# An MLP on unnormalised rows with the spread root applied to its products, and expert rounds that end with a lone whole pass

## What was changed

The norm stage and the splitting stage go. Beside the residual product ScalarE squares each finished tile of x and rounds x times the gain, VectorE makes the remainder, GpSimd adds up the squares, and four one-column matmuls sum them per token. In the first tile of the MLP the root and its reciprocal are made per token, put on diagonals and spread over the partitions by TensorE. Each gate product is multiplied with it by VectorE on its way out of PSUM into SBUF, and the tap and the convolution read it there; GpSimd multiplies the GELU with it ahead of the up product's factor. In the experts, the count of rounds is taken as if 2 of the 64-seat units and one pass stood outside of it, and after the last full round a whole pass follows alone.

```diff
@@ -96,7 +96,7 @@
     count = np.broadcast_to(np.arange((T // P + 1) * P, dtype=np.float32), (P, (T // P + 1) * P))
     token = index + P * np.arange(T // P, dtype=np.float32)[None, :]
     limits = np.broadcast_to(SEATS * np.arange(8, dtype=np.float32), (P, 8))
-    steps = np.broadcast_to(np.concatenate([4 * np.arange(32), 3 * np.arange(32)]).astype(np.float32), (P, 64))
+    steps = np.broadcast_to(np.concatenate([4 * np.arange(32) + 2, 3 * np.arange(32) + 1]).astype(np.float32), (P, 64))
     turns = TOP * token - T * TOP - TOP * np.arange(T // P, dtype=np.float32)[None, :]
     lists = np.concatenate([before, count, index, limits, steps, -1 - index, token - T, turns],
                            axis=1).astype(np.float32)
...
@@ -1095,17 +1045,14 @@
                 ada = Modulation(prog, merged, cond, 0, ADA_MERGE, 2)
                 y = [prog.sb(merged, name, [P, DK, T], R32) for name in ("y_hi", "y_lo")]
                 merge_branches(prog, ring, at["merge"], h, oT, y, 3, ada)
-                residual_product(prog, ring, at["w_out"], y, xT, ada=ada, x_loaded=x_loaded)
+                residual_product(prog, ring, at["w_out"], y, xT, ada=ada, x_loaded=x_loaded,
+                                 norm=(oT[:, 2, 0:3, :], norm_ffn, ffn_sums, *h))
                 ada.finish(prog, mod, ada_small)
         with ExitStack() as ffn:
-            h = split_pair(prog, ffn)
-            with ExitStack() as whole:
-                hT = prog.sb(whole, "hT_ffn", [P, DK, T])
-                norm_model(prog, xT, norm_ffn, hT)
-                split_tiles(prog, hT, *h)
+            spread = prog.sb(ffn, "spread", [P, T])
             ada = Modulation(prog, ffn, cond, ADA_MERGE, ADA * LAYERS, 3)
             for part in range(2):
-                conv_ffn(prog, ring, at, part, h, xT, conv_w, conv_b, ada)
+                conv_ffn(prog, ring, at, part, h, xT, conv_w, conv_b, ada, ffn_sums, spread)
             ada.finish(prog, mod, ada_small)
         with prog.stage("none") as (block, s):
             @block.sync
...
@@ -1516,13 +1463,33 @@
             w = ring.slot(c0 + m // 4, DK, 512)[:, :, (m % 4) * P:(m % 4 + 1) * P]
             pieces += [(c0 + m // 4, w[:, 0:4, :], False), (c0 + m // 4, w[:, 4:8, :], m % 4 == 3)]
         split = Split(prog, ctx, ring, pieces)
-        with prog.stage(*Split.SEMS, "added") as (block, s):
+        if norm:
+            squares, gain, sums, h_hi, h_lo = norm
+            totals = prog.ps(ctx, "totals", [P, 2, T])
+        with prog.stage(*Split.SEMS, "added", "squared", "gathered", "x_rounded", "totals_ready", "first_half") as (block, s):
             @block.sync
             def _(sp):
                 ring.run_ahead(sp, c0 + 2)
+            if norm:
+                @block.gpsimd
+                def _(pool):
+                    pool.wait_ge(s["squared"], 1)
+                    for m in range(1, DK - 1):
+                        pool.wait_ge(s["squared"], m + 1)
+                        if m >= 2:
+                            pool.wait_ge(s["gathered"], m - 1)
+                        pool.tensor_tensor(squares[:, 2, :], squares[:, 2, :], squares[:, m % 2, :],
+                                           ALU.add).then_inc(s["gathered"], 1)
+
             @block.tensor
             def _(pe):
+                def sum_squares(i, source):
+                    for t in range(TT):
+                        last = pe.matmul(totals[:, i, t:t + 1], source[:, t * P:(t + 1) * P], prog.ones[:, 0:1], start=True,
+                                         stop=True)
+                    last.then_inc(s["totals_ready"], 1)
+
                 for m in range(DK):
                     if m >= 4:
                         pe.wait_ge(s["added"], m - 3)
...
@@ -1530,13 +1497,34 @@
                         split.product(pe, s, 2 * m + half, banks[:, m % 4, :], *y, 4 * half, half == 0, half == 1)
                     if ada:
                         ada.sum_columns(pe, ADA_B + ADA_C * (m - 1))
+                if norm:
+                    pe.wait_ge(s["gathered"], DK - 2)
+                    sum_squares(0, squares[:, 2, :])
+                    pe.wait_ge(s["squared"], DK)
+                    sum_squares(1, squares[:, 1, :])
             @block.scalar
             def _(act):
+                def square(m):
+                    act.wait_ge(s["added"], m + 1)
+                    if m >= 3:
+                        act.wait_ge(s["gathered"], m - 2)
+                    act.activation(squares[:, m % 2 if m else 2, :], xT[:, m, :], ACT.Square).then_inc(s["squared"], 1)
+
+                def round_x(m):
+                    act.activation(h_hi[:, m, :], xT[:, m, :], ACT.Copy, scale=gain[:, m:m + 1]).then_inc(s["x_rounded"], 1)
+
                 for i in range(2 * DK):
                     if ada and i % 2 == 0:
                         ada.load(act, ADA_B + ADA_C * (i // 2 - 1))
                     split.round(act, s, i)
+                    if norm and i % 2 == 1 and i >= 5:
+                        square((i - 5) // 2)
+                        round_x((i - 5) // 2)
+                if norm:
+                    for m in (DK - 2, DK - 1):
+                        square(m)
+                        round_x(m)
             @block.vector
             def _(dve):
...
@@ -1546,6 +1534,11 @@
                     dve.scalar_tensor_tensor(out=xT[:, m, :], in0=banks[:, m % 4, :], scalar=scale, in1=xT[:, m, :],
                                              op0=ALU.mult, op1=ALU.add).then_inc(s["added"], 1)
+                def rest_of_x(m):
+                    dve.wait_ge(s["x_rounded"], m + 1)
+                    dve.scalar_tensor_tensor(out=h_lo[:, m, :], in0=xT[:, m, :], scalar=gain[:, m:m + 1],
+                                             in1=h_hi[:, m, :].bitcast(F32), op0=ALU.mult, op1=ALU.subtract)
+
                 if x_loaded is not None:
                     dve.wait_ge(x_loaded, 16)
                 for m in range(DK):
...
@@ -1553,12 +1546,23 @@
                     split.rest(dve, s, 2 * m + 1)
                     if m >= 1:
                         add(m - 1)
+                    if norm and m >= 3:
+                        rest_of_x(m - 3)
                     if ada:
                         ada.add_rows(dve, ADA_C)
                 add(DK - 1)
-
-
-def conv_ffn(prog, ring, at, part, h, xT, conv_w, conv_b, ada):
+                if norm:
+                    for m in (DK - 3, DK - 2):
+                        rest_of_x(m)
+                    dve.wait_ge(s["totals_ready"], 1)
+                    dve.tensor_copy(sums[:, 0, :], totals[:, 0, 0:TT]).then_inc(s["first_half"], 1)
+                    rest_of_x(DK - 1)
+                    dve.wait_ge(s["first_half"], 1)
+                    dve.wait_ge(s["totals_ready"], 2)
+                    dve.tensor_tensor(sums[:, 0, :], sums[:, 0, :], totals[:, 1, 0:TT], ALU.add)
+
+
+def conv_ffn(prog, ring, at, part, h, xT, conv_w, conv_b, ada, sums, spread):
     nc = prog.nc
...
@@ -1583,11 +1592,21 @@
                     pieces += [(c0 + m // 2, w[:, 0:4, :], False),
                                (c0 + m // 2, w[:, 4:8, :], (m % 2 == 1 or m == FH - 1) and j == 1)]
             split = Split(prog, up, ring, pieces)
-            with prog.stage(*Split.SEMS, "tap_ready", "conv_ready", "gelu_ready", "hid_ready", "hid_rounded",
-                            "rest_ready", "step") as (block, s):
+            with prog.stage(*Split.SEMS, "gate_ready", "tap_ready", "conv_ready", "gelu_ready", "scaled", "hid_ready",
+                            "hid_rounded", "rest_ready", "step", "root_ready", "rstd_ready", "diagonal_ready", "spread_made",
+                            "spread_ready") as (block, s):
                 @block.sync
                 def _(sp):
                     ring.run_ahead(sp, c0 + (FH + 1) // 2)
+
+                @block.gpsimd
+                def _(pool):
+                    if opens:
+                        pool.wait_ge(s["spread_ready"], 1)
+                    for m in range(FH):
+                        pool.wait_ge(s["gelu_ready"], m + 1)
+                        pool.tensor_tensor(taps[:, m % 2, :], taps[:, m % 2, :], spread[:, :],
+                                           ALU.mult).then_inc(s["scaled"], 1)
                 @block.tensor
                 def _(pe):
...
@@ -1595,19 +1614,25 @@
                         for j, bank in enumerate((gate_ps, up_ps)):
                             if m >= 2:
-                                pe.wait_ge(s["conv_ready"] if j == 0 else s["hid_ready"], m - 1)
+                                pe.wait_ge(s["gate_ready"] if j == 0 else s["hid_ready"], m - 1)
                             for half in range(2):
                                 split.product(pe, s, 4 * m + 2 * j + half, bank[:, m % 2, :], h_hi, h_lo, 4 * half,
                                               half == 0, half == 1)
+                            if opens and m == 0 and j == 0:
```

(82 more changed lines are left out.)

## What the kernel has to compute

```python
def first_block(...):
    ...
    x = x + (gates * proj).sum(axis=2) @ w_out[l]
    x = x + conv_ffn(rms_norm(x, norm_ffn[l]), w_gate[l], w_up[l], conv_w[l], conv_b[l], w_down[l])

def rms_norm(x, g):
    return x * rsqrt(mean(x * x, axis=-1) + 1e-6) * g

# conv_ffn: gelu(causal conv over 3 tokens of (h @ w_gate), plus conv_b) * (h @ w_up), then @ w_down

def moe_ffn(h, ...):
    ...   # scores, top 8 experts of each token
    hb = silu(xb @ w_gate[e]) * (xb @ w_up[e])      # for the tokens xb of each expert e
    return (hb @ w_down[e]) * ws[:, None]           # then summed over each token's experts, plus a shared expert
```

## The kernel as it stood

| | |
|---|---|
| median of 3 runs | 3582.48 us |
| profiled execution | 3583.85 us, its span 3582.0 us |
| TensorE busy (share of the span) | 3209.9 us (90%) |
| VectorE, ScalarE, GpSimd busy | 1600.9, 982.4, 218.7 us |
| mean DMA rate | 210 GB/s |
| expert passes (two layers) | 94, with 141 loads each of gate, up and down matrices, 1024.0 KB each |
| last scatter issued, first and second layer | 2322.39 us, 3495.0 us |
| product of PSUM and SBUF on VectorE, 128x512 (line 1656) | 687 ns |
| GpSimd in 3513 to 3582 us | 16.77 us in 6 operations on 128x1024 |

### Profiler output for the unedited kernel

How to read it: one execution, slowest core, us unless ns; L and a number is a source line. 1 busy time by engine, 2 the same in 40 slices (tenths; PEclk the granted TensorE clock), 3 DMA queues, 4 the chain that set the end, 5 groups by cost and what they waited for, 6 DMA issues and landing times. The chain is left out here.

```text
span 3582.0 us, 46492 instructions
## 1 busy us (share of the span) xinstructions
PE 3209.9 (90%) x14500; PEld 2064.1 (58%) x14501; DVE 1600.9 (45%) x4106; ACT 982.4 (27%) x2061; POOL 218.7 (6%) x212
## 2 busy tenths in 40 slices
PE   7898999979999898988999999879899799998995
PEld 5655668857777656864444444366587544444444
DVE  2385456656656355444323323264633433323235
ACT  4274342323233244321111111133532211111110
POOL 0000000000000000000111111100000011111111
PEclk9698999989999999988999999979999799999997
DMA  5201116634544301315999999761031389999985
GB/s 203 72 2 48 42 51 193 203 124 145 186 159 133 125 21 42 118 36 211 412 399 403 402 400 396 309 262 51 17 97 56 150 359 403 409 400 397 393 348 223
DMA packets 287451, 752.36 MB, mean 210 GB/s; under 512 B 25743, under 2 KB 167265, under 8 KB 230984
## 3 DMA queue, kind: packets, MB, share of 16 engines
q1 hardware_dynamic: 234312, 632.62, 46.5%
q0 software_dynamic: 27648, 67.51, 4.8%
q10 hardware_dynamic: 25344, 50.33, 4.2%
HBM read 724.85 MB, written 58.72 MB: 219 GB/s over the span
## 5 line engine op out<-in xcount | busy, mean ns | idle before, releaser
L2739 PE MATMUL up_ps<-experts,x_turned 128*64 128x512 f32 (+1 forms) x2256 | 703.7, 629 | 92.1 <-DMA experts<-in_w_up_dram 72.6
L2739 PEld LDWEIGHTS up_ps<-experts,x_turned 128*64 128x64 f32 (+1 forms) x2256 | 270.1, 162 | 454.2 <-issue 441.2
L289 DVE TENSOR_TENSOR pieces_lo<-weights,pieces_hi 128x512 fp32r<-128x512 f32 (+1 forms) x468 | 316.1, 684 | 459.5 <-ACT pieces_hi L283 458.8
L283 ACT CAST pieces_hi<-weights 128x512 fp32r<-128x512 f32 (+1 forms) x468 | 284.3, 614 | 581.5 <-PE gate_ps L301 163.2
L2763 PE MATMUL y_ps<-experts,hid_turned 128*64 128x512 f32 (+1 forms) x1128 | 345.6, 601 | 1.6 <-ACT hid_turned L2819 1.6
L2886 DVE TENSOR_TENSOR hid_seats<-up_ps,gated 128x256 f32<-128x256 f32 x94 | 57.5, 611 | 578.8 <-ACT gated L2812 578.8
L299 PE MATMUL gate_ps<-h_hi,pieces_hi 128*128 128x512 f32 x624 | 248.9, 399 | 31.9 <-DVE pieces_lo L289 31.9
L2812 ACT ACTIVATE gated<-up_ps 128x256 f32<-128x256 f32 x94 | 36.1, 384 | 773.8 <-PE up_ps L2739 773.8
L301 PE MATMUL gate_ps<-h_hi,pieces_lo 128*128 128x512 f32 x624 | 245.9, 394 | 0.0
L300 PE MATMUL gate_ps<-h_lo,pieces_hi 128*128 128x512 f32 x624 | 245.7, 394 | 0.0
L2763 PEld LDWEIGHTS y_ps<-experts,hid_turned 128*64 128x64 f32 (+1 forms) x1128 | 117.4, 154 | 222.3 <-issue 222.3
(11 more groups left out here) (441 smaller groups left out, 5047.2 us busy)
## 6 DMA issues: line engine op xcount, KB each, us to landing
experts<-in_w_gate_dram SPq DMA_DIRECT2D x141, 1024.0 KB, 7.3
experts<-in_w_up_dram SPq DMA_DIRECT2D x141, 1024.0 KB, 12.0
experts<-in_w_down_dram SPq DMA_DIRECT2D x141, 1024.0 KB, 15.9
ada_weights<-in_w_ada_dram ACTq DMA_DIRECT2D x48, 1024.0 KB, 5.2
rows_sb<-results SPq DMA_DIRECT2D x16, 2048.0 KB, 23.4
weights<-in_w_in_dram SPq DMA_DIRECT2D x57, 512.0 KB, 4.3
weights<-in_w_in_dram SPq DMA_DIRECT2D x12, 2048.0 KB, 11.0
weights<-in_w_out_dram SPq DMA_DIRECT2D x6, 2048.0 KB, 8.1
```

Source lines behind the costliest of these rows:

```text
L283: act.copy(self.like(view, self.hi[:, i % self.BUFFERS, :, :]), view).then_inc(s["hi_ready"], 1)
L289: dve.tensor_tensor(lo, view, hi.bitcast(F32), ALU.subtract).then_inc(s["lo_ready"], 1)
L2739: made = pe.matmul(up_ps[part, b, :].rearrange("p (h n) -> p h n", h=2), xT[:, b, k, part], experts.up(b + i)[:, :, k, :], start=(k == 0), ...
```

## Measured

The kernel needs nearly the same time, 0.44% less.

The changed kernel takes 3565.12 us in the median (3555.86 to 3577.05, 7 runs) beside 3581.55 us of the kernel before; the ratio is 0.9956, 95% interval 0.9942 to 0.997. It is faster, by about 16 us and not by 34.

| stretch | before | after | difference |
|---|---|---|---|
| first residual product to first up product of the MLP | 87.2 us | 64.8 us | -22.4 |
| first up product to last down product of the MLP | 383.4 us | 411.4 us | +28.0 |
| experts, first layer: first scatter to first read of the results | 641.7 us | 629.5 us | -12.2 |
| experts, second layer: last residual product to last scatter | 720.5 us | 706.7 us | -13.8 |

The account below looks back on a forecast made before the run. TensorE was taken to set the pace, fed by VectorE in one stretch and by weight transfers in the other. Gains of about 1 us in norm and MLP and 33 us in the experts gave 3548 us, range 3536 to 3561.

Parts of the forecast that it names:

- GpSimd's product of GELU and spread root: End of each MLP half: scaling 0.7 us and this product, estimated 1.4 us, stand in line, so 2.2 us twice.
- The norm stages: Before the first MLP product: about 24 us of norm and splitting go, about 2.3 us stay, gain about 22 us.
- longer first tile: First tile of the MLP: it waits about 3 us for the spread root.
- The ends of the two MLP parts: End of each MLP half: the scaling and a GpSimd product in line cost 2.2 us, twice.
- The scaling in VectorE's chain: Each of 20 MLP tiles: scaling ahead of the tap, about 0.69 us and a handover, stalls some 0.7 us, 14 us.
- The forecast of no slack: MLP tile: TensorE's two remaining pieces, 5.4 us, run dry near 888.5, the next weight piece being ready near 888.33.
- The sum of the MLP: Norm and MLP together: the norm's gain less stalls, first-tile wait and ends leaves a gain of about 1 us.
- The experts: Both layers: the empty last pair pass goes, 6.29 MB at 389 GB/s, 16.2 us each; with some overhead 33 us together.
- The danger that was named: Experts: new count adds a whole pass, 8 us per layer; with MLP stalls eating the norm's gain, 3600 us; slower: 0.03.

## Afterwards

### Why the prediction was wrong

The time was forecast at 3548 us, 34 us faster; measured were 3565.12 us, about 16 us faster (ratio 0.9956, 0.9942 to 0.997). From the first product of the MLP's up matrix on, the profiled execution lost 28.0 us where some 18 were forecast (14 for the scaling, 2.2 twice for the ends); its experts gave 26.0 where 33 were forecast, and its norm stages with the first tile 22.4 where 19 were (22 less 3).

**The main cause: GpSimd's product held back VectorE ahead of the piece of weights that TensorE waits for.** The forecast charged GpSimd's product of GELU and spread root only at the ends of the two MLP parts, 2.2 us each together with the scaling, and took it to be free in all other tiles. In fact it runs while VectorE adds its three modulation rows, slows them from 749 to 1,014 ns in the mean, and these rows stand ahead of the next tile's first weight remainder. With that product alone moved to VectorE, the MLP's stretch fell from 411.4 to 393.2 us, the rows took 750 ns again, and the kernel took 3545.95 us. With the remainder put ahead of the rows the stretch was 383.8 us, as before the change (383.4), and the kernel took 3537.85 us although the rows stayed slow. The Trainium skill says on the page SBUF — State Buffer, section Who interferes with whom, that a VectorE instruction with two SBUF inputs contends with a GpSimd instruction that reads SBUF, and that the ports they share are an exclusive lock, with the order of issue deciding who blocks. The trace agrees: the rows and the remainders have two SBUF inputs, and single rows took up to 1,820 ns where 740 to 756 ns were the range before.

**The norm stages, forecast at 22 us gained: about right.** The stretch around them shrank by 22.4 us, with about 1.8 us of longer first tile in it, for which 3 us were forecast. The forecast let the sums of squares begin at 782.99 us; the whole trace has the first at 781.29.

**The ends of the two MLP parts, forecast at 2.2 us each: too large.** TensorE's wait ahead of the first down product grew from 4.27 to 4.59 us and from 3.85 to 4.04, 0.3 and 0.2 us.

**The scaling in VectorE's chain, forecast at 0.7 us in each of 20 tiles, 14 us: the mechanism was right, the size too large.** With GpSimd out of the way and both scalings on VectorE the MLP lost 9.8 us, and the waits were 3.6 us in ten tiles, about half of what was forecast; by these numbers the chain had some 0.3 us of slack in the mean tile (an estimate: 0.7 us of scaling less 0.36 of wait). The forecast of no slack rested on one tile.

**The sum of the MLP.** A gain of 1 us was forecast for norm and MLP together; with the experts left as they were the kernel was 8 us slower (ratio 1.0023, 1.0012 to 1.0034). The two costs don't add up: a GpSimd product alone, in the kernel before, costs the stretch 7.7 us, the two scalings without GpSimd 9.8, the change with both 28.0. In the kernel before with such a product added and in the changed kernel alike, GpSimd's product starts about 4.1 us after the gate product. Without the scaling it meets the first remainder in most tiles and delays the second, which isn't wanted yet; with the chain some 0.8 us later it delays the third row, and with it the first remainder, which is.

**The experts, forecast at 33 us: the pass went as forecast, but its price was too high.** The last pair pass of each layer was empty, and the change drops it without adding any (92 passes in place of 94). It was priced by its transfers, 6.29 MB at 389 GB/s or 16.2 us. At the end of a layer the weights are ahead, and TensorE runs one pass after another: 7.09 us of up products, 3.65 of down products and the turns, about 12.5 us. The experts' stretches shrank by 12.2 and 13.8 us in the changed kernel and by 27.4 us together with the experts' part alone (3555.86 us, ratio 0.9921, 0.9905 to 0.9938). The ratio by itself doesn't exclude 33 us.

**What stays open.** The two halves alone give +8 and -28 us, which is -20 and not -16; the intervals are about 4 us to either side for the first and 6 for the second, so nothing more is to be read from the difference. The danger that was named, a whole pass more in each layer, did not come.

### What to carry to other kernels

An operation moved to GpSimd is not free for VectorE: look at what VectorE does at the time when GpSimd's operation will start, and whether anybody waits for what follows it. Operations with two SBUF inputs were held back here, and so was the plain product of a tile and a scalar that begins some of the modulation sums: 0.48 us in the kernel before, up to 1.52 us beside GpSimd's product. In an in-order chain that feeds TensorE, put the operation that TensorE waits for ahead of side work such as the modulation rows here: that reorder alone was worth about 31 us. Price a dropped pass at the end of a stream by the engine that is busy in the tail, not by the transfers that are limiting in the middle.

### What the runs showed of the hardware that was not expected

GpSimd's product of 128x512 elements, recorded with 1.29 to 1.84 us, delays VectorE by 0.85 us (three rows 3.23 for 2.38 us) to 1.1 us (two remainders 2.38 for 1.28 us) when it starts in the middle of such a series. The same product made by VectorE took 0.68 us, so handing it to GpSimd cost VectorE more time than making it there.
